# Sums of squares placed behind six of eight K steps of the next stage's first tile

## The edit

`stats` is called later in TensorE's program at three places: ahead of the first MLP, of the shared latent (`M_KV`) and of the second MLP. There the first tile of the stage now runs K steps 0 to 5, then `stats`, then K steps 6 and 7. For this the first of the four MLP groups stands ahead of TensorE's loop, which runs three times instead of four. The programs of the other engines are as before.

```diff
--- before.py
+++ after.py
@@ -853,26 +853,33 @@
                 for j in range(2, KD):
                     dense(M_OUT[layer] + j, tiles(mh), tiles(ml))
                 x0 = (8, 24)[layer]
-                stats((24, 45)[layer])
                 m0, h0 = M_MLP[layer], GROUP * NGROUP * layer
 
                 def group(i, base):
                     for j in range(GROUP):
-                        dense(m0 + base + j, tiles(xh), tiles(xl), i=i, k=KD,
-                              ready=(x_lo, lambda kk: x0 + kk + 1) if j == 0 else None)
+                        if j == 0 and i is None:
+                            dense(m0, tiles(xh), tiles(xl), ready=(x_lo, lambda kk: x0 + kk + 1), part=range(KD - 2))
+                            stats((24, 45)[layer])
+                            dense(m0, tiles(xh), tiles(xl), ready=(x_lo, lambda kk: x0 + kk + 1), part=range(KD - 2, KD))
+                        else:
+                            dense(m0 + base + j, tiles(xh), tiles(xl), i=i, k=KD)
                     for j in range(KD):
                         dense(m0 + base + GROUP + j, tiles(mh), tiles(ml), i=i, k=KD,
                               ready=(h_lo, lambda kk: at(h0 + base // 2 + kk + 1, i, GROUP)) if j == 0 else None)
 
-                with pe.Fori(0, NGROUP) as i:
-                    group(i, 0)
+                group(None, 0)
+                with pe.Fori(0, NGROUP - 1) as i:
+                    group(i, LAP)
 
             out_and_mlp(0)
 
 
-            stats(32)
-            for j in range(3):
-                dense(M_KV + j, tiles(xh), tiles(xl), ready=(x_lo, lambda kk: 16 + kk + 1) if j == 0 else None)
+            for part in (range(KD - 2), range(KD - 2, KD)):
+                dense(M_KV, tiles(xh), tiles(xl), ready=(x_lo, lambda kk: 16 + kk + 1), part=part)
+                if 0 in part:
+                    stats(32)
+            for j in range(1, 3):
+                dense(M_KV + j, tiles(xh), tiles(xl))
             stats(34)
             for j in range(5):
                 dense(M_BIN + j, tiles(mh), tiles(ml), ready=(mem_lo, lambda kk: 16 + kk + 1) if j == 0 else None)
```

## The program it belongs to

```python
def rmsnorm(x, g):
    y = x * lax.rsqrt(jnp.mean(x * x, axis=-1, keepdims=True) + EPS)
    return y * g

# in each layer l:
h = h + jnp.concatenate([mix, om], axis=-1) @ w_out
u = rmsnorm(h, mlp_norm[l]) @ w_up[l]                  # 1024 -> 4096
h = h + jnp.square(jax.nn.relu(u)) @ w_down[l]         # 4096 -> 1024
# once, between layer 0 and layer 1:
ckr = rmsnorm(h, kv_norm) @ w_dkv                      # the shared latent
```

## The kernel as it stood

| what | before |
|---|---|
| time, median of 3 runs | 1713.85 us (1711.11 to 1716.33) |
| profiled execution | 1711.88 us, span 1710.1 us |
| TensorE matmul busy | 1603.4 us (94%) |
| VectorE busy | 833.6 us (49%) |
| ScalarE busy | 562.3 us (33%) |
| mean granted TensorE clock | 0.97 |

### One profiled run, no edit

The page is one execution under the profiler, slowest core; times in us unless marked ns, Lnnn a source line. Parts: engine busy times, 40 slices in busy tenths (PEclk is TensorE's granted clock), DMA queues, the critical chain, the costliest instruction groups (busy, mean ns, idle before and its releaser), DMA issues.

```text
span 1710.1 us, 29033 instructions
## 1 busy us (share of the span) xinstructions
PE 1603.4 (94%) x11509; PEld 1481.6 (87%) x11509; DVE 833.6 (49%) x1227; ACT 562.3 (33%) x879; POOL 79.5 (5%) x93
## 2 busy tenths in 40 slices
PE   3889999878999999999989689999999999999998
PEld 3778999768999999999988456776799999999998
DVE  5845566654542433334576645655454334243343
ACT  4412222333331322323342115554333223132243
POOL 1720000001000000000000000000000000000000
PEclk8899999979999999999999889999999999999999
DMA  6433322203223222222233221543132322222221
GB/s 194 147 122 89 91 87 76 76 27 105 75 87 87 74 86 86 86 74 86 75 90 101 61 79 41 147 133 97 50 87 75 87 74 86 85 74 86 75 85 55
DMA packets 228795, 149.41 MB, mean 87 GB/s; under 512 B 11057, under 2 KB 222402, under 8 KB 228706
## 3 DMA queue, kind: packets, MB, share of 16 engines
q1 hardware_dynamic: 218802, 123.75, 25.2%
q0 software_dynamic: 6112, 20.54, 3.9%
q10 hardware_dynamic: 3792, 3.93, 0.7%
HBM read 140.52 MB, written 7.68 MB: 87 GB/s over the span
## 4 chain that ended last, share of the span: by engine, by line
PE 83%; DVE 11%; ACT 3%; issue 1%; DMA 1%; DVEq 0%; ACTq 0%; SPq 0%
PE ps L576 63%; PE ps L1050 3%; PE ps L1008 2%; DVE wl L1512 2%; PE ps L1077 2%; PE ps L991 1%; PE ps L918 1%; DVE ml L1516 1%; PE ps L953 1%; PE ps L954 1%; PE ps L704 1%; DVE ss L1522 1%; DVE t L1806 1%; PE ps L781 1%; ACT wh L1155 1%
## 5 line engine op out<-in xcount | busy, mean ns | idle before, releaser
L576 PE MATMUL ps<-xh,wh 128*128 128x288 f32 x1542 | 338.7, 302 | 2.2 <-DVE wl L1512 2.2
L576 PE MATMUL ps<-mh,wh 128*128 128x288 f32 (+1 forms) x1424 | 318.4, 300 | 17.9 <-DVE wl L1512 16.6
L576 PE MATMUL ps<-xh,wl 128*128 128x288 f32 x1542 | 331.6, 297 | 0.0
L576 PE MATMUL ps<-xl,wh 128*128 128x288 f32 x1542 | 331.5, 297 | 0.0
L576 PE MATMUL ps<-ml,wh 128*128 128x288 f32 (+1 forms) x1424 | 316.0, 298 | 0.0
L576 PE MATMUL ps<-mh,wl 128*128 128x288 f32 (+1 forms) x1424 | 315.9, 298 | 0.0
L1155 ACT ACTIVATE wh<-raw 128x1024 fp32r<-128x1024 f32 (+1 forms) x195 | 202.2, 1037 | 280.0 <-PE ps L576 262.1
L1512 DVE TENSOR_TENSOR wl<-raw,wh 128x1024 fp32r<-128x1024 f32 (+1 forms) x195 | 236.1, 1211 | 90.1 <-ACT wh L1155 88.7
L576 PEld LDWEIGHTS ps<-xh,wh 128*128 128x128 f32 x1542 | 250.6, 190 | 9.7 <-issue 5.3
L576 PEld LDWEIGHTS ps<-mh,wh 128*128 128x128 f32 x1424 | 236.8, 192 | 20.7 <-DVE wl L1512 17.2
L576 PEld LDWEIGHTS ps<-xl,wh 128*128 128x128 f32 x1542 | 250.1, 190 | 0.0
(11 more groups left out here) (296 smaller groups left out, 1440.9 us busy)
## 6 DMA issues: line engine op xcount, KB each, us to landing
raw<-in_w_up SPq DMA_DIRECT2D x64, 512.0 KB, 4.0
raw<-in_w_down SPq DMA_DIRECT2D x64, 512.0 KB, 3.6
pages<-in_cache_mla SPq DMA_DIRECT2D x128, 160.0 KB, 2.2
raw<-in_a_w_in SPq DMA_DIRECT2D x26, 512.0 KB, 4.0
memkc<-in_cache_mem_k POOLq DMA_DIRECT2D x16, 256.0 KB, 3.9
memvc<-in_cache_mem_v POOLq DMA_DIRECT2D x16, 256.0 KB, 4.5
raw<-in_a_w_out SPq DMA_DIRECT2D x8, 512.0 KB, 4.2
raw<-in_b_w_out SPq DMA_DIRECT2D x8, 512.0 KB, 4.7
```

The lines of the kernel that those rows point to most:

```text
L576: last = mm(ps[:, 2 * (m % 2) + c, 0:n], w[:, s, kk, :], x(kk, col, n), start=(kk == 0 and nth == 0), stop=(kk == k - 1 and nth == 2))
```

## Expected

The prediction took TensorE, busy for 94% of the span, to bound the kernel. Delays of 2.2, 2.1 and 1.3 us, together 5.6, plus 3.4 us of clock loss gave 1722.5 us, range 1717.5 to 1728.

## Measured

Change in run time: +0.41%.

| | before | after |
|---|---|---|
| median, 22 runs each | 1714.11 us | 1720.16 us |
| ratio of the two, 95% interval | | 1.0041 [1.0028, 1.0054], slower |
| span of the profiled execution | 1710.1 us | 1716.6 us |
| TensorE matmul busy | 1603.4 us | 1606.0 us |

The change costs 6 to 7 us. One run of each kernel took far longer than the others (1807.84 and 2277.77 us), and the ratio leaves these two out.

A forecast was written before the change was run, and what follows sets the result against it.

The forecast's parts named there:

- delayed sums with a chain behind them: At three places the sums start 2.25 us later, delaying root, 3.75 us reciprocal and the next tile's 1.23 us weight split.
- The idle time ahead of the sums: TensorE idles 2.54 us before the sums at each of three places; six K steps, 4.8 us, fill it.
- The size of the delay: Loss of 2.2 us at the first MLP, 2.1 in the latent stage, 1.3 at the second MLP, together 5.6 us.
- no slack: Before the change, the next tile's weight split ends at 458.00 us and that tile starts at 458.16.
- The clock: Behind the longer waits at the three places, a 1.7 us clock loss about twice in three, 3.4 us more.
- The longer straight program: First MLP group ahead of TensorE's loop: the prediction said the peeled loop saves next to nothing.
- The strongest way to the other side: The split comes out in time, three idle times of 2.54 us go, for 1706.5 us; chance of faster 0.05.

## Afterwards

### Why the prediction was right

The prediction was 1722.5 us (range 1717.5 to 1728) against 1714 before; measured were 1720.16 us, ratio 1.0041 [1.0028, 1.0054].

- **The cause, delayed sums with a chain behind them, is shown.** The sums of squares start 2.1 us later after the last residual eviction (4.52 us instead of 2.43), because six K steps (4.8 us) fill an idle time of 2.54. Behind them stand the root, the 3.75 us reciprocal and the 1.23 us split of the second tile's weights, and the second tile waits for that split: 4.5, 4.3 and 5.8 us in the changed kernel. With the split moved ahead of root and reciprocal on ScalarE and VectorE, and TensorE's program left as changed, the time fell from 1720.16 to 1712.77 us.
- **The idle time ahead of the sums was TensorE's, but not TensorE's to fill.** With the sums behind three K steps, which fit the idle time, the kernel took 1713.37 us, ratio 1.0001 to before. What binds is the chain residual, square, add, sums, root, reciprocal, split. Work put into its wait buys nothing as long as the next work waits for the end of the same chain. Three K steps together with the earlier split gave 1705.16 us, ratio 0.9942.
- **The size of the delay was put somewhat high.** The prediction took 2.2, 2.1 and 1.3 us for the three places (first MLP, latent stage, second MLP), 5.6 in all. From the last residual eviction to the second tile's first matmul they grew from 9.89 to 11.77 us, from 9.89 to 11.58 and from 12.07 to 13.04, so by 1.88, 1.69 and 0.97, 4.5 in all. The sums moved by 2.1 us rather than 2.25, and the root followed them 0.1 us sooner. Nor was there quite "no slack" in the first MLP before: its second tile started 0.16 us behind the end of the split, and 0.06 us behind it in the changed kernel.
- **The clock.** The prediction charged 1.7 us for a fall of the clock behind a longer wait, two times in three, so 3.4 us in all. In the profiled execution all three second tiles began near half clock (granted 0.56, 0.57 and 0.54 over 3.4 us), about 1.5 us each and 4.6 us together; before, the second tiles ran at 1.00. A lower clock was not a matter of this one execution: the mean granted clock of a whole run was 0.962 to 0.968 in 21 of the 22 runs of the changed kernel, on average 0.965, and 0.966 to 0.972 in 31 of the kernel before, on average 0.968. Where in those runs the clock fell is not known.
- **What the prediction left out** is that the latent stage gives back most of what it loses. Its second tile lost 1.7 us by the later split and 1.5 by the clock, yet that stage, up to the first output tile of layer 1, took 374.61 us against 374.28, while the first MLP lost 3.25 us and the second 2.37. A later tile there waits for a split that VectorE's own row of work ends, in both kernels, and its wait shrank from 3.08 to 1.98 us: 1.1 us back. The window behind that tile ran at full clock instead of 0.72 (1.7 us over 6).
- **That the forecast came so near is in part luck.** In the profiled execution the delay was 1.1 us less than forecast, the clock took 1.2 more, and the latent stage gave back 2.8: errors of both signs. Of the 2.8, the 1.7 of the clock cannot be counted on. In the profiled executions of six kernels (before, changed and four variants) the clock fell at that later tile in four, behind waits of 3.08 to 3.27 us; it stayed up in the changed kernel (1.98 us) and with six K steps and the split first (3.16 us), while with three K steps and the split first it fell behind a wait of 3.16 us as well.
- **The longer straight program costs nothing that shows.** With the MLP group ahead of the loop and the sums in their old place the kernel took 1712.5 us, ratio 0.9989 [0.9969, 1.0009].
- The strongest way to the other side, that the split would come out in time, did not happen: program order on VectorE keeps the split behind the reciprocal, whatever TensorE does.

The Trainium skill, page "VectorE: DVE Perf Modes", section "First, the fixed hardware budget", says that a reciprocal is an iterative divide that repeats in the pipe. The trace shows its time only: 3.75 us for 128x576, against 0.75 and 0.76 us for VectorE's two additions of that shape in the chain; it is the longest link of the chain.

### What to carry to other kernels

Before filling an engine's idle time, look at what ended the wait and what else hangs on the same chain: if the engine's next work but one waits for the chain's end, the idle time only moves there, and what the filler overshoots by comes on top (here an overshoot of 2.1 us delayed the second tiles by 1.0 to 1.9 us). Start the chain as early as its input allows (fill with no more work than the wait is long), and take out of its row whatever does not need its result, here the weight split that stood behind a reciprocal only by program order. Look one step further as well: with the split first, the late reciprocal still held up the third tile through its eviction.

### What the runs showed of the hardware that was not expected

The length of a wait alone did not tell whether the clock would fall. The waits of 4.3 to 5.8 us were followed by half clock at three of three places. Of the shorter ones, 2.14 us was followed by 0.71 over 3.5 us and 2.87 by 0.55, while 3.22 and 3.40 us were followed by 1.00. The plainest case is a wait of 2.51 or 2.52 us at one tile ahead of the first MLP, where all six programs are alike: 0.57 in the changed kernel's profiled execution, 1.00 in the other five.

The Trainium skill, page "TensorE: Matmul & The Clock Gate", section "Part 1: The HAM clock gate", says that the gate passes either half or all of the clock's pulses, and that the number of slow matmuls of one kernel differs from run to run. The trace fits the first: behind the changed kernel's wait of 4.53 us pairs of matmuls started 0.48 us apart and, from about 464 us on, 0.27 apart, so a granted 0.56 over 3.44 us is a stretch at the lower of the two levels (1.2 GHz) and a rest at the upper (2.4 GHz). The second no run here shows, since each kernel has one trace.

The matmuls also had two paces at the same granted clock of 1.00. In the profiled execution of the kernel with the sums behind three K steps, a tile of 48 matmuls of the first MLP's loop took 6.24 us, and 6.40 in its second MLP; in the other five kernels' profiled executions both took 6.40. That execution took 1702.14 us where that kernel's median is 1713.37; what sets the pace was not found.
